# First product of the key and value compression: weights moving instead of stationary, position sums on VectorE

## What was changed

In the first product the roles are swapped. A chunk of the ring is now 4 steps of 128 rows by all 256 columns. For each step and each head a block of 32 windows (128x32) is stationary, and 256 columns of weights move past it; head b goes to column group b of TensorE, so to the partitions 32b to 32b+31 of the bank. The result has windows on the partitions and hidden features along the free dimension. The position vector is no longer a column of `XW`: VectorE multiplies each step's weights by the vector, one value a partition, and sums the 16 steps into `WINDOW_HIDDEN`; a product with a matrix of ones sums it over the partitions and adds it to the bank. The last step of a chunk waits until VectorE has read that chunk. After gelu, two transposes a matrix on TensorE and a copy on VectorE bring the result into the layout that the second product reads.

```diff
--- before.py
+++ after.py
@@ -302,6 +302,7 @@
         HID = big[:, 37, :].rearrange("p (v c n) -> p v c n", v=2, c=2)
         W2K = big[:, 38, 0:256].rearrange("p (c n) -> p c n", c=2)
         W2V = big[:, 38, 256:384].rearrange("p (c n) -> p c n", c=2)
+        WINDOW_HIDDEN = big[:, 39, :].rearrange("p (v n) -> p v n", v=2)
         KCT = ot
         VBD = selw[:, :, :].rearrange("p a n -> p (a n)").rearrange("p (g n) -> p g n", g=4)
         BRAW, BB = [work[:, (6 + j) * T:(7 + j) * T].rearrange("p (c i h) -> p c i h", c=2, i=NST) for j in range(2)]
@@ -414,9 +415,8 @@
                 sp.dma_start(W2K[:, :, half * HD:(half + 1) * HD], w2[0].rearrange("(c p) d -> p c d", p=P)).then_inc(sem("w2_loaded"), 16)
             sp.dma_start(W2V, w2[1].rearrange("(c p) d -> p c d", p=P)).then_inc(sem("w2_loaded"), 16)
             for v in range(2):
-                for c in range(2):
-                    for half in range(2):
-                        chunk(w_chunk(W["nsa_cmp_w1_2"][v], half * 8 * P, KD, c * P, P), KD, P)
+                for i in range(4):
+                    chunk(w_chunk(W["nsa_cmp_w1_2"][v], 4 * i * P, 4, 0, 2 * P), 4, 2 * P)
 
             def turns(i):
                 if i >= N_EB:
@@ -666,16 +666,27 @@
                 turn4(lambda a: CTWICE[:, c, a].rearrange("p d n -> p (d n)"))
             pe.wait_ge(sem("windows"), 16 * 16)
             for v in range(2):
+                bank = open_tile()
+                for i in range(4):
+                    w = slot_view(take_chunk(), 4, 2 * P)
+                    for q in range(4):
+                        jp = 4 * i + q
+                        if q == 3:
+                            pe.wait_ge(sem("position_ready"), 4 * v + i + 1)
+                        for b in range(4):
+                            x = XW[v][:, b, 2 * jp:2 * jp + CMP_STRIDE * (NC - 1) + 1:CMP_STRIDE]
+                            ins = pe.matmul(bank[32 * b:32 * (b + 1), 0:2 * P], x, w[:, q, :], start=(jp == 0), stop=False, tile_position=(0, 32 * b))
+                    ins.then_inc(chunk_used, 1)
+                pe.matmul(bank[:, 0:2 * P], ones[:, :], WINDOW_HIDDEN[:, v, :], start=False, stop=True).then_inc(sem("hidden_cmp"), 1)
+            turn0 = ct.tile
+            for v in range(2):
+                evacuated(pe, turn0 - 2 + v)
+                bank = open_tile()
                 for c in range(2):
-                    bank = open_tile()
-                    for half in range(2):
-                        w = slot_view(take_chunk(), KD, P)
-                        for q in range(KD):
-                            jp = half * KD + q
-                            x = XW[v][:, :, 2 * jp:2 * jp + CMP_STRIDE * (NW - 1) + 1:CMP_STRIDE]
-                            ins = pe.matmul(bank[:, 0:4 * NW], w[:, q, :], x, start=(jp == 0), stop=(jp == 15))
-                        ins.then_inc(chunk_used, 1)
-            pe.wait_ge(sem("hidden_cmp"), 4)
+                    ins = pe.transpose(bank[:, c * P:(c + 1) * P], WINDOW_HIDDEN[:, v, c * P:(c + 1) * P], ident[:, :])
+                ins.then_inc(turned, 1)
+            for v in range(2):
+                evacuated(pe, turn0 + v)
             pe.wait_ge(sem("w2_loaded"), 48)
             bank = open_tile()
             for c in range(2):
@@ -876,14 +887,11 @@
 
             ct.chunk, ct.tile = ct.chunk + len(WIN1), ct.tile + len(WIN1) + 4
             for v in range(2):
-                for c in range(2):
-                    ct.chunk += 2
-                    act.wait_ge(chunk_used, ct.chunk)
-                    act.wait_ge(sem("position_ready"), 2 * v + c + 1)
-                    windows = bank_of(ct.tile)[:, 0:4 * NW].rearrange("p (g n) -> p g n", g=4)[:, :, 0:NC]
-                    act_(HID[:, v, c, :].rearrange("p (g n) -> p g n", g=4), windows, ACT.Gelu_apprx_tanh, bias=PB[:, 2 * v + c:2 * v + c + 1])\
-                        .then_inc(sem("hidden_cmp"), 1)
-                    ct.tile += 1
+                ct.chunk += 4
+                act.wait_ge(sem("hidden_cmp"), v + 1)
+                free_bank(act_(WINDOW_HIDDEN[:, v, :], bank_of(ct.tile)[:, 0:2 * P], ACT.Gelu_apprx_tanh), ct.tile)
+                ct.tile += 1
+            ct.tile += 2
             ct.tile += 2
             t0 = ct.tile
             assert t0 == SSM_TILE0
@@ -1151,8 +1159,7 @@
             ct.step("squares", KD)
             apply_norm(GS1, shifted=True)
             for v in range(2):
-                link(V.memset(XW[v][:, :, T - 1:XT], 0.0))
-                V.tensor_copy(XW[v][:, 0, T:XT:2], col("nsa_cmp_pos_2", 16 * v, CMP_STRIDE)).then_inc(sem("window_pad"), 1)
+                V.memset(XW[v][:, :, T - 1:XT], 0.0).then_inc(sem("window_pad"), 1)
 
             for to in WIN1_TO:
                 n = take_tile(1)
@@ -1171,13 +1178,25 @@
                         free_bank(ins, n)
             link(V.memset(VBD, 0.0))
             for v in range(2):
-                for c in range(2):
-                    ct.chunk += 2
-                    dve.wait_ge(chunk_used, ct.chunk)
-                    V.tensor_copy(PB[:, 2 * v + c:2 * v + c + 1], bank_of(ct.tile)[:, NC:NW]).then_inc(sem("position_ready"), 1)
-                    dve.wait_ge(sem("hidden_cmp"), 2 * v + c + 1)
-                    free_bank(V.memset(small2[:, 196 + 2 * v + c:197 + 2 * v + c], 0.0), ct.tile)
-                    ct.tile += 1
+                for i in range(4):
+                    c = ct.chunk + 4 * v + i
+                    dve.wait_ge(chunk_loaded[c % NSLOT], 16 * (c // NSLOT + 1))
+                    w, acc = slot_view(c, 4, 2 * P), WINDOW_HIDDEN[:, v, :]
+                    for q in range(4):
+                        position = col("nsa_cmp_pos_2", 16 * v + 4 * i + q)
+                        if i + q == 0:
+                            ins = V.tensor_scalar(acc, w[:, q, :], position, None, MUL)
+                        else:
+                            ins = V.scalar_tensor_tensor(out=acc, in0=w[:, q, :], scalar=position, in1=acc, op0=MUL, op1=ADD)
+                        if q < 3:
+                            link(ins)
+                        else:
+                            ins.then_inc(sem("position_ready"), 1)
+                            dve.wait_ge(sem("position_ready"), 4 * v + i + 1)
+            ct.chunk, ct.tile = ct.chunk + 8, ct.tile + 2
+            for v in range(2):
+                n = take_turned()
+                free_bank(V.tensor_copy(HID[:, v, :, :], bank_of(n)[:, 0:2 * P].rearrange("p (c n) -> p c n", c=2)), n)
             n = take_turned()
             free_bank(V.tensor_copy(KCT[:, :], bank_of(n)[:, 0:P]), n)
             n = take_turned()
```

## What the kernel has to compute

```python
CMP_BLOCK, CMP_STRIDE, HEAD_DIM = 32, 16, 64      # CMP_HIDDEN = 256

def compress_kv(kv, pos, w1, w2):
    Bsz, L, G, hd = kv.shape
    n_cmp = (L - CMP_BLOCK) // CMP_STRIDE + 1
    idx = jnp.arange(n_cmp)[:, None] * CMP_STRIDE + jnp.arange(CMP_BLOCK)[None, :]
    blocks = kv[:, idx] + pos[:, None, :]
    blocks = jnp.swapaxes(blocks, 2, 3).reshape(Bsz, n_cmp, G, CMP_BLOCK * hd)
    return jax.nn.gelu(blocks @ w1) @ w2
...
    kc = compress_kv(k_cmp, cmp_pos[0], cmp_w1[0], cmp_w2[0])
    vc = compress_kv(v_cmp, cmp_pos[1], cmp_w1[1], cmp_w2[1])
```

## The kernel as it stood

| | before |
|---|---|
| time, median of 3 (lowest to highest) | 2583.25 us (2580.28 to 2585.89) |
| profiled execution: its time, its span | 2579.6 us, 2577.9 us |
| TensorE matmul busy | 2449.0 us, 95% |
| TensorE weight load busy | 1608.9 us, 62% |
| VectorE busy | 1394.5 us, 54% |
| ScalarE busy | 489.9 us, 19% |
| chain that ended last | TensorE 91%, VectorE 5% |
| share of L676 in that chain | 1% |

### Profiler output for the unedited kernel

One profiled execution on the slowest core, in us unless ns is written; L12 is line 12 of the kernel. 1 busy time (PEld: TensorE's weight loads), 2 busy tenths in 40 slices (PEclk: granted clock), 3 DMA queues, 4 the chain that ended last, 5 costly groups with the idle time before them and its releaser, 6 DMA issues.

```text
span 2577.9 us, 28860 instructions
## 1 busy us (share of the span) xinstructions
PE 2449.0 (95%) x10852; PEld 1608.9 (62%) x10852; DVE 1394.5 (54%) x2425; ACT 489.9 (19%) x1041; POOL 795.9 (31%) x708
## 2 busy tenths in 40 slices
PE   8998999999999999799999998999899999799995
PEld 6875468888864444488888843634557885433331
DVE  5558369877744663653476522498896432411113
ACT  2006121100022330211000111001584000311111
POOL 6410134455554006843455201000100540123331
PEclk9999999999999999799999999999899999799997
DMA  5320247733234114333233133433100334489993
GB/s 136 91 73 1 74 133 211 227 107 94 82 86 126 58 58 124 100 94 82 82 89 92 56 108 93 139 109 86 38 1 18 98 85 147 182 354 378 374 351 145
DMA packets 350017, 321.19 MB, mean 125 GB/s; under 512 B 32844, under 2 KB 323585, under 8 KB 337167
## 3 DMA queue, kind: packets, MB, share of 16 engines
q1 hardware_dynamic: 327468, 268.57, 33.0%
q10 hardware_dynamic: 5136, 27.27, 3.2%
q0 software_dynamic: 17280, 23.54, 2.8%
HBM read 354.52 MB, written 25.17 MB: 147 GB/s over the span
## 4 chain that ended last, share of the span: by engine, by line
PE 91%; DVE 5%; issue 1%; DMA 1%; ACT 1%; SPq 0%; POOL 0%; POOLq 0%; DVEq 0%; ACTq 0%
PE bank L1678 30%; PE bank L1609 25%; PE bank L1717 12%; PE bank L836 6%; PE bank L858 3%; PE bank L1788 2%; PE bank L1837 2%; PE bank L1819 2%; PE bank L676 1%; PE bank L823 1%; PE bank L1960 1%; PE bank L1629 1%; PE bank L704 1%; PE bank L714 1%; DVE hT L2331 1%
## 5 line engine op out<-in xcount | busy, mean ns | idle before, releaser
L1609 PE MATMUL bank<-xnT,ring 128*128 128x512 f32 (+2 forms) x736 | 326.0, 600 | 5.7 <-ACT xnT L2027 4.5
L1678 PE MATMUL bank<-xnT,ring 128*128 128x256 f32 x1024 | 257.0, 388 | 18.7 <-ACT xnT L2027 16.3
L1609 PEld LDWEIGHTS bank<-xnT,ring 128*128 128x128 f32 (+2 forms) x736 | 137.2, 188 | 189.6 <-issue 184.9
L1678 PE MATMUL bank<-big,ring 128*128 128x256 f32 x1024 | 242.5, 380 | 0.0
L1678 PEld LDWEIGHTS bank<-xnT,ring 128*128 128x128 f32 x1024 | 196.3, 193 | 53.0 <-ACT xnT L2027 13.9
L1678 PEld LDWEIGHTS bank<-big,ring 128*128 128x128 f32 x1024 | 193.9, 190 | 27.2 <-issue 1.2
L2027 ACT ACTIVATE work<-bank 128x512 f32<-128x512 f32 (+2 forms) x213 | 110.6, 546 | 425.4 <-PE bank L836 236.2
L2027 ACT ACTIVATE rinv<-bank 128x256 f32<-128x256 f32 (+1 forms) x57 | 22.1, 388 | 793.8 <-PE bank L1678 621.5
L488 POOL TENSOR_TENSOR work<-ring 128x512 f32<-128x512 f32 x32 | 44.0, 1376 | 328.6 <-PE bank L1678 188.6
L1609 PE MATMUL bank<-big,ring 128*128 128x512 f32 x288 | 125.9, 599 | 0.0
L836 PE MATMUL bank<-big,work 128*64 128x512 f32 x384 | 118.4, 616 | 7.6 <-issue 6.5
(11 more groups left out here) (433 smaller groups left out, 4664.0 us busy)
## 6 DMA issues: line engine op xcount, KB each, us to landing
ring<-in_mlp_w_up_dram SPq DMA_DIRECT2D x64, 512.0 KB, 4.4
ring<-in_mlp_w_down_dram SPq DMA_DIRECT2D x64, 512.0 KB, 4.6
big<-in_moe_w_down_dram SPq DMA_DIRECT2D x32, 1024.0 KB, 9.0
work<-in_ada_w_dram ACTq DMA_DIRECT2D x32, 768.0 KB, 4.8
ring<-in_w_in_dram SPq DMA_DIRECT2D x40, 512.0 KB, 3.8
big<-in_moe_w_gate_dram SPq DMA_DIRECT2D x16, 1024.0 KB
big<-in_moe_w_up_dram SPq DMA_DIRECT2D x16, 1024.0 KB
ring<-in_moe_w_gate_dram SPq DMA_DIRECT2D x16, 1024.0 KB, 11.4
```

Of the source, the lines that this page charges most:

```text
L1609: ins = pe.matmul(bank[0:m, 0:n], w[:, q, :], rhs(k), start=(k == 0), stop=(k == total - 1))
L1678: ins = pe.matmul(product(r), left[r][:, kp, :], rhs(r, kp), start=(first and kp == kps[0]), stop=(last and kp == kps[-1]), skip_group_che ...
```

## Measured

The kernel needs nearly the same time, 0.3% less.

The changed kernel takes 2576.86 us (median of 12 runs, 2572.08 to 2580.36), against 2583.74 us before (12 runs, 2579.74 to 2591.69): 6.9 us less, a ratio of 0.997 with a 95% interval of 0.9962 to 0.9979, which is 5.4 to 9.8 us less.

What follows compares the result with a forecast made beforehand. TensorE was taken to set the time, held back in the stage by VectorE's sums: 16.2 us of sums until 1638.9, then 3.2, so the second product starts 7.5 us earlier; 2575.8 us forecast, range 2571.5 to 2581.0.

Steps and rivals of the forecast that it cites:

- VectorE, with its sums, would not let TensorE keep all of the gain: First product: TensorE alone would save 14.5 us, but each chunk's fourth step waits for VectorE's sums, leaving 7.5 us.
- The sums: VectorE's position sums, from 1622.75 us: 30 dependent multiply-adds, 2 multiplications and handovers, 14.5 + 0.7 + 1.0 = 16.2 us.
- The step from the last sum to the second product: End of the stage: last four matmuls, ones product, activation, two transposes and a copy in a row, about 3.2 us.
- the forecast 7.5 us: Saving in the stage: the second product starts at about 1642.1 us instead of 1649.6.
- whatever TensorE gains here should reach the end: Behind the first product TensorE is busy for all of a 148.00 us stretch, so its gain should reach the end.
- A pass of 0.057 us: First product: four column groups run side by side, 0.057 us for 256 columns, so 256 passes take 14.6 us.
- The way to the other side: First product: short passes on strided blocks don't overlap, 256 at 0.214 us take 54.7 us, kernel 2611 us; slower: 0.08.

## Afterwards

### Why the prediction was right, and where its reasons were not

In what follows a pass is one of the two instructions that TensorE records for a float32 matmul. The stage runs from the first pass of the compression's first product to the start of its second product, and the position sums are VectorE's multiplications of the weights by the position vector.

The main cause: with the windows stationary and the weights moving, the first product costs TensorE half of what it did, 14.3 us instead of 29.1, and of the 14.8 us gained 7.1 are given back inside the same stage. It costs half since each stationary 128 columns, in one block or as four column groups of 32, now meet 256 moving columns at the time in which a block met 132 before: 0.22 to 0.23 us. The stage went from 29.81 to 22.13 us. The difference of 7.7 us agrees with the measured gain of 6.9 us (2583.74 to 2576.86), whose interval is 5.4 to 9.8 us.

The sum, term by term, in profiles of single executions:

| term | us |
|---|---|
| passes: 29.09 before; 7.15 + 7.14 with the weights moving and no sums | -14.8 |
| ones products, transposes, copies: the stage without sums (16.96) less its passes (14.29) less the 0.72 from the last pass to the second product before | +1.9 |
| waiting for the position sums: the stage with them (22.13) less without them (16.96) | +5.2 |
| together | -7.7 |

- That VectorE, with its sums, would not let TensorE keep all of the gain was right, and it is shown: with the sums and the waits for them left out, and nothing else, the stage fell by 5.2 us and the kernel from 2576.86 to 2571.84 us. The sums were forecast to take 16.2 us, from 1622.75 us on; they took 16.4 (1624.41 to 1640.78, in an execution in which everything there came 1.6 to 1.7 us later). The step from the last sum to the second product was forecast at 3.2 us and took 2.8. The two misses have opposite signs, so part of the closeness of the forecast 7.5 us to the 7.7 of the stage is luck. The forecast of 2575.8 us for the kernel is 1.1 us under the median, less than the width of the interval.
- That whatever TensorE gains here should reach the end held as far as the profiles can show it: from the second product to the product of queries and compressed keys it was 152.39 us before and 152.37 after. From there to the end single profiles differ by up to 9 us: the three longer ones (780.8 to 782.6) had a mean granted clock of 0.94 there, the three shorter ones (773.7 to 777.2) of 0.95. So only the medians speak for the end.
- A pass of 0.057 us, since four column groups run side by side: that had the right number (0.056), and the wrong credit. With the same windows as one stationary block of 128 columns, no column groups and no sums, 64 passes took 14.6 us, and with its sums that kernel took 2572.99 us. What pays is the swap: TensorE no longer loads a 128x128 block 128 times for only 132 columns each, but 64 times for 256. A pass with a block of 128 stationary columns costs 0.227 us with 132 columns moving (29.09 / 128) and 0.226 with 256 (7.24 / 32); four passes in four column groups take the same, 4 x 0.056 = 0.224 us. So before the change the moving columns did not set the length of a pass. The weight loads fill most of it: they were busy for 26.17 of the 29.81 us, 0.204 us a pass. That they set it is argued from this, as no run changed the loads alone. The prediction never asked what bounds a pass before the change.

The busy times of the stage before (length; TensorE, weight load, VectorE, ScalarE, GpSimd; clock; DMA share; GB/s):

```profile
1619.77:1649.58 29.81, 29.10 (x131) 26.17 (x129) 3.64 (x13) 2.75 (x5) 0.00 (x0) 1.00 0.65 193
```

- The way to the other side, short passes that don't overlap (0.214 us each, 2611 us), did not come about: four in turn cost 0.056 us each. It depends on the order, though. With the eight passes of a head one behind another in the same column group a pass cost 0.123 us on average, the stage took 40.72 us and the kernel 2596.61 us. Passes that had only their own group started 0.216 us apart there, so the price of 0.214 us for no overlap was a fair one; the average is lower since neighbouring heads ran two by two. The section "Key Properties" of the Trainium skill's page "TensorEngine Tiling (Array Packing)" says that different tiles can load weights and multiply in parallel; the 0.056 us agree, and the 0.123 us show how much of that the order can take away.
- Not foreseen: the wait for the first sums leaves TensorE idle for 3.4 us, and its granted clock (1.00 is the full 2.4 GHz) may fall. It stayed at 1.00 in the profiled execution of the changed kernel. In the profiles of two other kernels with the same wait, the one with a head's passes in a row and the one with a single stationary block, it fell to 0.50 (1.2 GHz) while TensorE stood idle, and stayed there for some 5.6 us of passes. Under "What's actually happening" the page "TensorE: Matmul & The Clock Gate" of the Trainium skill says that activity is what releases the throttle; the two falls in an idle stretch agree. How often the changed kernel itself meets this stays open: one execution of it was profiled.
- Open too is why the kernel with one stationary block of 128 columns is 3.9 us under the changed one in its median while its stage is not shorter. The intervals (0.9945 to 0.9973, and 0.9962 to 0.9979) overlap, and the remainder from the product of queries and compressed keys to the end took from 773.7 to 782.6 us in single profiles. For the same reason the medians don't settle what the sums cost in that form: without them it took 2572.16 us, only 0.8 less, though its stage was 6.4 us shorter.

### What to carry to other kernels

Before splitting a product into column groups, look at what a pass is bound by: where 128x128 loads stand against few moving columns, swapping the roles so that more columns pass by each load can give the whole gain, with full blocks too, as it did here. Work that is moved to another engine has to start early enough and take no longer than what waits for it: here the sums on VectorE began 2.9 us after TensorE's first pass and took 16.4 us against 14.3 us of passes, which cost 5.2 us of the gain. If column groups are used, let neighbours in the queue go to different ones.

### What the runs showed of the hardware

- Passes over 256 columns with 32-column stationary blocks: 0.056 us each when four column groups take turns, 0.123 us on average when eight in a row go to the same one, and 0.216 us from start to start where one group has TensorE alone, all at the full granted clock.
- With 128 stationary columns a pass took 0.227 us with 132 moving columns and 0.226 with 256.
- Stationary blocks of 128 columns that were read with a stride of 16 elements did not make the passes longer in a row: 0.226 us over 256 columns, and 0.24 us for the large products with dense blocks (242.5 us for 1024 passes in the page of before and of after alike, a mean over all clocks). The single loads did get longer in the records, 291 to 319 ns against 190 to 208 ns for the dense blocks of the kernel before, but that is more than the 226 ns from pass to pass, so they overlapped.
- In three profiles TensorE stood idle for 3.4 us in this stage. In two of them the granted clock fell to 0.50 before the next pass, in the third it stayed at 1.00.
- The 3556 passes behind this part of the kernel kept TensorE busy for between 705.4 and 714.1 us in the six profiles, with the same code there.
